# A four-layer decoder step on one core: first loads on two queues and by halves, last banks turned, copied and stored one by one

## The edit

At the start, the prompt and the sample rows are loaded by ScalarE's queue, the prompt in two halves by column; SP loads the gains first and then unit 0 in four pieces, two for its first two chunks and two for the others; the eight small loads go to SP, behind units 1 to 3. TensorE turns the gains first, then chunks 0 to 3 with the first half of the prompt and 4 to 7 with the second; chunk c goes to bank c (chunk 7 to the columns behind the gains). It starts the first group when chunks 0 to 3 are copied and unit 0's first half is split, and waits for the second half at the third chunk. VectorE and ScalarE interleave the work on x with that on unit 0's halves; ScalarE makes the squares after the high parts. In the first layer `norm_var` goes ahead of `take_small`.

At the end, the sum of old x and scaled y for the first four chunks is made on TensorE: it turns old x into three banks by plain matmuls with the identity as the moving operand, and adds the turned y on top; VectorE only scales these chunks. The other four are added on VectorE as before and turned chunk by chunk. The fillers around the last broadcast go. Each bank is copied when it is done (five on ScalarE, the sixth on VectorE), and SP stores the prompt rows in four pieces of 128 rows by 512 columns.

The core of the diff (declarations and the wait of group 1 for all copies of x are left out):

```diff
@@ scalar: the start
+            act.dma_start(tok_in[0:DEC, 2, :], x_sample.rearrange("b t n -> (b t) n")).then_inc(xs_loaded, 16)
+            xp = x_prompt[0].rearrange("(t p) n -> p t n", p=P)
+            act.dma_start(tok_in[:, 0:2, 0:512], xp[:, :, 0:512]).then_inc(xs_loaded, 16)
+            act.dma_start(tok_in[:, 0:2, 512:1024], xp[:, :, 512:1024]).then_inc(x_rest_loaded, 16)
...
             act.wait_ge(gains_copied, 1)
-            new_x(subs[0], range(0, 4))
+            for c in (0, 1):
+                high_x(c)
+            act.wait_ge(first_loaded, 32)
+            high_first(0).then_inc(first_high, 1)
+            for c in (2, 3):
+                high_x(c)
+            act.wait_ge(loaded[0], 32)
+            high_first(2).then_inc(w_high, 1)
+            split[0] = 1
+            for c in range(4, NC):
+                high_x(c)
+            for c in range(3):
+                nc.scalar.activation(sq[:, c, :], x[:, c, :], ACT.Square).then_inc(x_squared, 1)
             split_to(2)
-            new_x(subs[0], range(4, NC))
+            for c in range(3, NC):
+                nc.scalar.activation(sq[:, c, :], x[:, c, :], ACT.Square).then_inc(x_squared, 1)
@@ scalar: the end
+            for half, tt in ((0, 0), (0, 1), (0, 2), (1, 0), (1, 2)):
                 n = TOK[tt][1]
+                act.wait_ge(y_turned, 3 * half + tt + 1)
+                nc.scalar.activation(y_tok[0:n, tt, 512 * half:512 * half + 512], ps[0:n, out_bank(half, tt), :],
+                                     ACT.Copy).then_inc(y_out, 1)
+            act.wait_ge(y_out, 5)
@@ vector: the start
             V.tensor_copy(gains[:, :], ps[:, 7, 0:gain_rows]).then_inc(gains_copied, 1)
             dve.wait_ge(gains_copied, 1)
+            for c in range(3):
+                copy_x(c)
+            low_x(subs[0], 0)
+            copy_x(3)
+            low_x(subs[0], 1)
+            copy_x(4)
+            dve.wait_ge(first_high, 1)
+            low_first(0).then_inc(first_low, 1)
+            for c in (5, 6, 7):
+                copy_x(c)
+                low_x(subs[0], c - 3)
+            dve.wait_ge(w_high, 1)
+            low_first(2).then_inc(w_low, 1)
+            split[0] = 1
+            for c in (5, 6, 7):
+                low_x(subs[0], c)
@@ vector: the first layer, and the end
                 split_to(s.ins[0].end + 1)
+                norm_var(pre)
                 if s.i == 0:
                     take_small()
-                norm_var(pre)
...
                 scale_y(0)
-                for c in range(NC):
+                if s.i + 1 == len(subs):
+                    for c in range(1, HC + 1):
+                        scale_y(c)
+                for c in range(HC if s.i + 1 == len(subs) else 0, NC):
...
+            dve.wait_ge(y_turned, 5)
+            V.tensor_copy(y_tok[:, 1, 512:1024], ps[:, out_bank(1, 1), :]).then_inc(y_out_dve, 1)
@@ tensor: the start
+                    if u == 0:
+                        pe.wait_ge(first_low, 1)
+                    else:
+                        pe.wait_ge(w_low, u + 1)
...
+                            if u == 0 and j == 2:
+                                pe.wait_ge(w_low, 1)
...
+            pe.wait_ge(xs_loaded, 32)
+            for c in range(NC - 1):
+                if c == 4:
+                    pe.wait_ge(x_rest_loaded, 16)
+                turn_x(c)
...
-            pe.wait_ge(x_updated, NC)
+            pe.wait_ge(x_updated, 4)
@@ tensor: the end
-                keep_busy(4 * s.outs[0].set + 3, 4)
-                norm_bcast(2 * s.i + 1)
-                keep_busy(4 * s.outs[0].set + 3, 6)
+                if s.i + 1 < len(subs):
+                    keep_busy(4 * s.outs[0].set + 3, 4)
+                    norm_bcast(2 * s.i + 1)
+                    keep_busy(4 * s.outs[0].set + 3, 6)
+            def turn_old(tt):
+                t0, n = TOK[tt]
+                for c in range(HC):
+                    MM(ps[0:n, out_bank(0, tt), P * c:P * c + P], x[:, c, t0:t0 + n], ident[:, :],
+                       start=(c == 0), stop=False, skip_group_check=True)
+            turn_old(0)
+            norm_bcast(2 * len(subs) - 1)
+            turn_old(1)
+            turn_old(2)
+            for c in range(HC):
+                pe.wait_ge(y_scaled, NC * (len(subs) - 1) + c + 1)
+                for tt, (t0, n) in enumerate(TOK):
+                    mm = MM(ps[0:n, out_bank(0, tt), P * c:P * c + P], y[:, c, t0:t0 + n], ident[:, :],
+                            start=False, stop=True, skip_group_check=True)
+                    if c == HC - 1:
+                        mm.then_inc(y_turned, 1)
+            for c in range(HC, NC):
+                pe.wait_ge(x_updated, NC * len(subs) + c - HC + 1)
+                for tt, (t0, n) in enumerate(TOK):
+                    mm = TR(ps[0:n, out_bank(1, tt), P * (c - HC):P * (c - HC) + P], x[:, c, t0:t0 + n], ident[:, :])
@@ sync
+            for k, signal in ((0, first_loaded), (2, loaded[0])):
+                for half in range(2):
+                    sp.dma_start(wstage[:, 0, k:k + 2, 256 * half:256 * half + 256],
+                                 rows(ffn_w_in[0, 0])[:, k:k + 2, D_FF * half:D_FF * half + 256]).then_inc(signal, 16)
...
+                    if s.i == 0:
+                        load_small()
...
+            for half, tt, signal, n in ((0, 0, y_out, 1), (0, 1, y_out, 2), (1, 0, y_out, 4), (1, 1, y_out_dve, 1)):
+                sp.wait_ge(signal, n)
+                store(sp.dma_start(rows_out[:, tt, 512 * half:512 * half + 512], y_tok[:, tt, 512 * half:512 * half + 512]),
+                      y_stored, "y_stored")
```

More of the change, by code:

```diff
@@ L321, in trunk_kernel @@
         xs_loaded = sem("xs_loaded")
+        x_rest_loaded = sem("x_rest_loaded")
+        first_loaded = sem("first_loaded")
+        first_high = sem("first_high")
+        first_low = sem("first_low")
         consts_ready = sem("consts_ready")
@@ L465, in trunk_kernel, with x_col @@
                     unit_shape[g.unit0 + k] = (n, g.tiles * P)
+        def x_col(c):
+            return 512 - T if c == NC - 1 else 0
+        assert gain_rows <= 512 - T
         def norm_bank(norm):
@@ L489, in value_tile, with out_bank @@
             return (64 + 128 * (br + 1), 384, HEAD) if kind == "nsa" else (128, 256, P)
+        def out_bank(half, tt):
+            a, b = 4 * subs[-1].outs[0].set, 4 * subs[-1].outs[1].set
+            return ((a, a + 1, a + 2), (a + 3, b + 1, b + 2))[half][tt]
         def value_home(s):
@@ new lines, in high_x @@
+            def high_x(c):
+                act.wait_ge(x_updated, c + 1)
+                nc.scalar.activation(x_hi[:, c, :], x[:, c, :], ACT.Copy, scale=pre_gain(subs[0], c)).then_inc(x_high, 1)
+            act.wait_ge(gains_copied, 1)
+            for c in (0, 1):
[6 more added lines that the diff above has]
+            high_first(2).then_inc(w_high, 1)
@@ L835, in _ @@
                     new_x(subs[s.i + 1])
-            for c in range(6):
-                tt, half = c // 2, c % 2
+            for half, tt in ((0, 0), (0, 1), (0, 2), (1, 0), (1, 2)):
                 n = TOK[tt][1]
-                act.wait_ge(y_turned, c + 1)
-                nc.scalar.activation(y_tok[0:n, tt, 512 * half:512 * half + 512], ps[0:n, c, :], ACT.Copy)\
-                    .then_inc(y_out, 1)
-            act.wait_ge(y_out, 6)
-            store(act.dma_start(y_prompt[0].rearrange("(t p) n -> p t n", p=P), y_tok[:, 0:2, :]), y_stored, "y_stored")
+                act.wait_ge(y_turned, 3 * half + tt + 1)
+                nc.scalar.activation(y_tok[0:n, tt, 512 * half:512 * half + 512], ps[0:n, out_bank(half, tt), :],
+                                     ACT.Copy).then_inc(y_out, 1)
+            act.wait_ge(y_out, 5)
             store(act.dma_start(y_sample.rearrange("b t n -> (b t) n"), y_tok[0:DEC, 2, :]), y_stored, "y_stored")
@@ L928, in _ @@
             dve.wait_ge(gains_copied, 3)
-            split_to(1)
-            for c in range(4):
-                low_x(subs[0], c)
             split_to(2)
-            for c in range(4, NC):
-                low_x(subs[0], c)
             def take_small():
@@ L1853, in _ @@
+            for c in range(HC, NC):
+                pe.wait_ge(x_updated, NC * len(subs) + c - HC + 1)
+                for tt, (t0, n) in enumerate(TOK):
+                    mm = TR(ps[0:n, out_bank(1, tt), P * (c - HC):P * (c - HC) + P], x[:, c, t0:t0 + n], ident[:, :])
+                    if c == NC - 1:
+                        mm.then_inc(y_turned, 1)
         @block.sync
         def _(sp):
-            for half in range(2):
-                sp.dma_start(wstage[:, 0, :, 256 * half:256 * half + 256],
-                             rows(ffn_w_in[0, 0])[:, 0:HC, D_FF * half:D_FF * half + 256]).then_inc(loaded[0], 16)
```

51 lines of the change are left out of this document (22 added, 29 removed).

## The program it belongs to

```python
def rms_norm(x, g):
    xf = x.astype(jnp.float32)
    y = xf * lax.rsqrt(jnp.mean(xf * xf, axis=-1, keepdims=True) + EPS)
    return (y * g.astype(jnp.float32)).astype(x.dtype)

def half_ffn(x, g_pre, g_post, w_in, w_out):
    gate, up = jnp.split(rms_norm(x, g_pre) @ w_in, 2, axis=-1)
    return x + 0.5 * rms_norm((jax.nn.silu(gate) * up) @ w_out, g_post)

    for i in range(DEPTH):
        xp = half_ffn(xp, g[0], g[1], ffn_w_in[i, 0], ffn_w_out[i, 0])
        ...                       # mixer of this layer
        xp = xp + rms_norm(yp, g[3])
        xp = half_ffn(xp, g[4], g[5], ffn_w_in[i, 1], ffn_w_out[i, 1])
```

## The kernel as it stood

| | us |
|---|---|
| median of 3 runs | 2225.14 (2223.97 to 2228.92) |
| profiled execution | 2224.42 |
| its span, first to last instruction | 2222.7 |
| its mean granted TensorE clock | 0.988 |
| TensorE busy | 2149.3 |
| VectorE busy | 1424.3 |
| ScalarE busy | 947.3 |
| GpSimd busy | 151.9 |

### One profiled run, no edit

The page is one execution under the profiler, slowest core; times in us unless marked ns, Lnnn a source line. Parts: engine busy times, 40 slices in busy tenths (PEclk is TensorE's granted clock), DMA queues, the critical chain, the costliest instruction groups (busy, mean ns, idle before and its releaser), DMA issues.

```text
span 2222.7 us, 41861 instructions
## 1 busy us (share of the span) xinstructions
PE 2149.3 (97%) x17494; PEld 2063.8 (93%) x17494; DVE 1424.3 (64%) x1642; ACT 947.3 (43%) x1125; POOL 151.9 (7%) x167
## 2 busy tenths in 40 slices
PE   7999999999999989899999999889999999999997
PEld 6999999999999965799999999779999999999997
DVE  5773977655664668476557656547656764777653
ACT  3443444444443435344344434534444444434432
POOL 3000100001000110010010001001001000101000
PEclk9999999999999989899999999989999999999999
DMA  6646455554646353455545554534554555354550
GB/s 208 193 166 200 134 172 175 173 176 152 193 164 217 124 186 129 158 160 174 190 143 188 176 195 152 189 97 152 180 180 151 189 178 191 129 183 158 172 205 21
DMA packets 286280, 370.79 MB, mean 167 GB/s; under 512 B 12375, under 2 KB 212520, under 8 KB 286084
## 3 DMA queue, kind: packets, MB, share of 16 engines
q1 hardware_dynamic: 285194, 367.31, 50.0%
q10 hardware_dynamic: 954, 1.57, 0.2%
HBM read 364.87 MB, written 8.11 MB: 168 GB/s over the span
## 4 chain that ended last, share of the span: by engine, by line
PE 77%; issue 10%; DVE 8%; ACT 2%; POOL 1%; POOLq 0%; DVEq 0%; ACTq 0%
PE ps L1395 23%; PE ps L1397 23%; PE ps L1396 23%; DVE y L1369 1%; DVE x L1375 1%; DVE w_low_ring L853 1%; PE ps L1619 1%; PE ps L1403 1%; POOL rs L618 1%; ACT w_high_ring L634 1%; PE ps L1552 1%; PE ps L1574 1%; DVE probs L1122 1%; PE ps L1413 1%; PE ps L1450 1%
## 5 line engine op out<-in xcount | busy, mean ns | idle before, releaser
L853 DVE TENSOR_TENSOR w_low_ring<-wstage,w_high_ring 128x2048 fp32r<-128x2048 f32 x332 | 728.6, 2229 | 263.9 <-ACT w_high_ring L634 184.3
L1395 PE MATMUL ps<-x_hi,w_high_ring 128*128 128x264 f32 x3112 | 889.4, 286 | 5.4 <-DVE w_low_ring L853 4.5
L1397 PE MATMUL ps<-x_hi,w_low_ring 128*128 128x264 f32 x3112 | 885.4, 285 | 0.0
L1396 PE MATMUL ps<-x_lo,w_high_ring 128*128 128x264 f32 x3112 | 884.3, 284 | 0.0
L1395 PEld LDWEIGHTS ps<-x_hi,w_high_ring 128*128 128x128 f32 x3112 | 587.1, 189 | 7.2 <-issue 6.3
L1396 PEld LDWEIGHTS ps<-x_lo,w_high_ring 128*128 128x128 f32 x3112 | 588.5, 189 | 0.0
L1397 PEld LDWEIGHTS ps<-x_hi,w_low_ring 128*128 128x128 f32 x3112 | 587.4, 189 | 0.0
L1395 PE MATMUL ps<-h_hi,w_high_ring 128*128 128x264 f32 x1664 | 474.1, 285 | 2.4 <-issue 2.4
L1397 PE MATMUL ps<-h_hi,w_low_ring 128*128 128x264 f32 x1664 | 474.3, 285 | 0.0
L1396 PE MATMUL ps<-h_lo,w_high_ring 128*128 128x264 f32 x1664 | 473.1, 284 | 0.0
L634 ACT ACTIVATE w_high_ring<-wstage 128x2048 fp32r<-128x2048 f32 (+2 forms) x172 | 307.0, 1816 | 299.5 <-PE ps L1397 288.2
(11 more groups left out here) (289 smaller groups left out, 1753.3 us busy)
## 6 DMA issues: line engine op xcount, KB each, us to landing
wstage<-in_ffn_w_in_dram SPq DMA_DIRECT2D x352, 512.0 KB, 5.1
wstage<-in_ffn_w_out_dram SPq DMA_DIRECT2D x160, 512.0 KB, 4.8
wstage<-in_conv_w_in_dram SPq DMA_DIRECT2D x48, 512.0 KB, 4.8
wstage<-in_nsa_w_in_dram SPq DMA_DIRECT2D x20, 512.0 KB, 4.9
wstage<-in_ffn_w_out_dram SPq DMA_DIRECT2D x32, 256.0 KB, 3.4
wstage<-in_conv_w_out_dram SPq DMA_DIRECT2D x16, 512.0 KB, 4.7
wstage<-in_cache_nsa_dram SPq DMA_DIRECT2D x16, 512.0 KB, 4.8
wstage<-in_diff_w_in_dram SPq DMA_DIRECT2D x16, 512.0 KB, 5.1
```

Source lines behind the costliest of these rows:

```text
L853: V.tensor_tensor(w_low_ring[:, u % RING, 0:n, 0:cols], wstage[:, stage_of["w", u] % RING, 0:n, 0:cols], w_high_ring[:, u % RING, 0:n, 0:c ...
L1395: MM(out, wh, hi, start=first, stop=False)
L1396: MM(out, wh, lo, start=False, stop=False)
L1397: return MM(out, wl, hi, start=False, stop=last)
```

## Expected

TensorE, busy for 97% of a 2222.7 us span, was taken as the bound, leaving only the two ends: 8.5 at the start plus 8.0 at the end, 16.5 in all, for a median of 2208.6 us; eight in ten within 2205.5 to 2214.

## Timing with the edit

The edit saved 0.69% of the run time.

The changed kernel takes 2211.51 us (median of 4 runs, 2209.49 to 2213.56), the kernel before beside it 2226.13: a ratio of 0.9931, with an interval of 0.9915 to 0.9947, so 14.6 us faster. The forecast was 2208.6 and 16.5 us.

The account below looks back on a forecast made before the run.

Parts of the forecast that it names:

- The start: Opening up to the first layer's first broadcast: 7.5 us from an earlier first group plus 1.0 from the variance, 8.5 gained.
- The even shares of the two queues: Opening loads: both queues share bandwidth equally, so the prompt's halves land at 6.0 and 8.8, unit 0's first half about 7.5.
- GpSimd's sum: First layer's start: GpSimd's sum of the squares would end near 25.5, 1.5 us ahead of the first group's end at 27.0.
- The variance first: First layer: variance ahead of the small constants starts some 2 us earlier, removing TensorE's 0.98 wait; 1.0 gained.
- The small loads: Start: eight loads moved to SP, 3.7 us of issues, lateness covered there; ScalarE rid of the same 3.7, no gain counted.
- a lost shift: Rival, 3%: the weight loop behind eight small loads delays the first layer, the start's 8.5 us goes: 2217.1.
- a late second queue: Rival, 15%: ScalarE's queue needs 3.7 us at the start, input lands 4 us later, start gains 4.5: 2212.6.
- the slower one: Rival, 3%: TensorE stays at its lower clock level after the broken start, for three groups if so: 2241.
- The end: From the last norm to the final store: overlapped sums, turns, copies and stores gain 8.0 us, bounds 6.5 to 8.8.
- TensorE's twelve matmuls on y: Kernel's end: twelve matmuls on scaled y at 0.22 each, 2.6 us in all, done by 2208.65.
- the rival of a low clock there: Rival, 6%: without fillers TensorE's clock falls at the last broadcast, so the end gains only about 4 us: 2212.6.
- four stores in series: Rival, 5%: the output's four pieces go one after the other, ending at 2222.6, so the end gains nothing: 2216.6.

Follow-up runs that it names:

- the changed kernel's second profile: The changed kernel unaltered, measured again beside two versions with altered orders: median 2211.66 us, ratio 0.9939 to the kernel before.

## Review

### Why the prediction was right, and where it was off

*The start* came to 8.3 for 8.5, but two errors partly cancel in it. The prompt's first half was taken to land at 6.0; where a turn waited for it, it came between 5.47 and 6.16. The step that failed is a half sentence, that the gains are turned "ahead of this, while it waits": in all eight profiles with this order they landed last, at 5.8 to 6.5. That put the first turn at 6.86 and the first group 0.8 late. VectorE's queue starts behind the first turns, so unit 1 should have been as late, at 21.7; it was ready at 21.2, where the sum had 20.9. Its rows in the changed kernel:

```profile
9.37 0.43 DVE L942 COPY x<-ps 128x264 f32<-128x264 f32 x1 [0.39 <-PE ps L1515]
...
18.16 0.75 DVE L970 TENSOR_SCALAR gains<-gains 128x32 f32<-128x32 f32 x1
18.94 5.05 DVE L879 TENSOR_TENSOR w_low_ring<-wstage,w_high_ring 128x2048 fp32r<-128x2048 f32 x2
```

The third copy ends at 9.80 instead of 9.0, and unit 1's low part, the first of the last row's two, follows 11.4 later instead of 11.9. In the 11.4 are 0.9 for two scalings of gains, which the sum left out; the copies, the low parts of x and those of unit 0's halves were priced 1.4 too high together (a low part of x at 0.63, where the first five here take 0.48). That only 0.3 was late at chunk 4 is therefore luck. It is also not always VectorE that paces chunk 4: in the changed kernel's second profile and with the sample rows last it waits for nothing, as the slower pace of TensorE lasted longer (chunks 0 to 3 in 8.1 and 8.4). The even shares of the two queues didn't hold either: the prompt's second half landed at 7.4 for 8.8, the first half of unit 0 by 8.9 for 7.5; neither was waited for.

GpSimd's sum was mis-sized: 26.4 instead of 25.5, so its slack is 0.85 and not 1.5. Two of its additions ran beside the low part of a whole unit and took 2.84 and 2.61 instead of 0.76; among the last six before, one did (2.63).

*The variance first* was worth 1.1 by its experiment (1.0 forecast), and it starts 1.9 earlier, as forecast; the shorter rsqrt, which would have removed the wait by itself, was lacking in the prediction. *The small loads* gave 0.7 that the sum didn't have: ScalarE's relief had no price in it. *The middle* kept the shift: 8.3 at the first broadcast, 8.3 at the last first scale, so the rivals of a lost shift and of a late second queue are out, as is the slower one; the first group's chunks 0 to 3 took 7.6.

*The end* fell short by 1.2, and the term is TensorE's twelve matmuls on y. The price of a record, 0.11, and two records for each, were right; the count of shapes was not thought of. Each chunk's two full tiles and one 8-row tile alternate, so 2.64 became 3.83 from the first to the start of the turns (2197.95 to 2201.78), and the last turns start 5.7 behind the first scale where the sum had 4.3 (the other 0.2 is one such pair in the matmuls on old x). The bounds of 0.11 and 0.22 for a matmul could not hold this, as they were both prices without a switch; the range of 6.5 to 8.8 for the whole end did hold the 6.8. VectorE's chain (5.2 for 5.28), the copies and the stores came as forecast: from the issue of the fourth bank's store to the end 3.9. The clock stayed at 1.00, so the rival of a low clock there is out; four stores in series would have ended where the kernel before did, and are out too.

*From the span to the median* 1.3 more was lost: the profile of before lay 0.7 under the median that the forecast started from, that of the changed kernel 2.0 under its own. Of the 2.9 between 2208.6 and 2211.51, 1.2 are the end, 0.2 the start, 0.2 the time around the span, and 1.3 this. The median thus lies in the wide range (2205.5 to 2214) and 0.5 above the forecast's own (2206 to 2211).

### What to carry to other kernels

At the ends of a kernel, ask of each stage whether the next needs all of it: banks handed on one by one gave most of the end's 6.8 us here, the final store in pieces 1.6 of it. Ask of every operand who lands last, the small ones too, and what stands first in the queue that issues it. And before the last microsecond is hunted, look how far the untouched middle scatters: two more edits, each visible at its marker, could not be told apart in the total. Check a sum term by term even where its result is right: two of the start's terms were off by 0.5 and 0.9 and partly cancelled.

### What the runs showed of the hardware

*Tiles of two shapes.* In plain fp32 matmuls, going from 128-column to 8-column stationary tiles and back costs TensorE about 0.3 us a pair (3.90 against 3.02 for the same 24 records). In the last turns the same mix costs nothing that shows: twelve with this alternation take 1.53. In the first turns, where the sample rows' stationary tile has 8 rows by 128 columns, a mix does cost. Three turns of a chunk take 0.82 there in the changed kernel. With the sample rows first, eight small ones and then full ones stand by themselves:

```profile
2.95 0.99 PE L1518 MATMUL ps<-ident,tok_in 8*128 8x8 f32 x8 [2.95 <-DMA tok_in<-in_x_sample_dram]
...
7.17 2.77 PE L1518 MATMUL ps<-ident,tok_in 128*128 128x128 f32 x12
```

By their starts these go at 0.11 and 0.21, which makes 0.53 for the same three.

*GpSimd behind VectorE.* The rsqrt on 128x3 takes 0.85 to 0.87 by itself and 2.84 where VectorE's low part of 2.28 has just begun (29.73 and 29.89 above); it ends 0.7 after that part. The Trainium skill has a rule for this (SBUF — State Buffer, "SBUF: two separate sides"): a VectorE operation with two SBUF inputs and a GpSimd operation that reads SBUF share a port pair by an exclusive lock, and the later one waits for the whole of the other. The traces agree: in the changed kernel's first profile all eleven rsqrt of 2.84 have such a part begun 0.16 ahead of them, and none of the thirteen of 0.85 to 0.87 has one beside it.

*A clock that may fall or not.* The same idle stretch of 1.87 us in the same kernel left TensorE at its upper level (2.4 GHz) in one execution and was followed by time at the lower (1.2) in another. Over the fourteen profiles three stretches between norms scatter, this one from 87.0 to 88.6 us, the second layer's mixer from 205.7 to 209.6 and the third's from 136.7 to 138.4; the granted clock goes with it. The first takes 87.0 to 87.1 in the eight profiles with a mean of 1.00 there and 88.3 to 88.6 in the six with 0.98; the third 136.7 to 136.9 in the six with 0.96 and 137.5 to 138.4 in the eight with 0.95; in the second the two longest, 209.5 and 209.6, are the two with 0.92, and the others, 205.7 to 207.8, have 0.93 or 0.94. What decides whether it falls isn't shown by these runs.

*Small loads beside large ones.* The last of the gains, half a KB issued at 2.49, landed at 6.43 in the changed kernel; the prompt's first half, 0.52 MB issued at 1.48 on the other queue, was there at 5.47 in the run with the gains third, where a turn waited for it. With one queue the same half KB took 4.7 us.
